# Output projection as seven quarter products of the Strassen-Winograd form

### What does this kernel compute?

```python
mix = sigmoid(gate_a) * (oa @ w_up_hgrn) + sigmoid(gate_b) * (ob @ w_up_attn)   # 512 x 1024
x = x + mix @ w_o                                                               # w_o: 1024 x 1024, the change is here
hm = rms_norm(x, mlp_norm_g)
x = x + square(relu(hm @ w_mlp_in)) @ w_mlp_out                                 # hidden width 4096
return rms_norm(x, final_norm_g)
```

### What does the change do?

With M the mix and W the weights of the output projection, both cut into two by two quarters (tokens by features, features by output columns), the product is taken as seven quarter products in place of eight: "11", "12" and "22" are quarters of W as loaded, "x" and "y" start as the two slabs of the "21" quarter and take the sums. The eight slabs become 14 virtual ones, two for each product, with 12 matmuls each where a slab had 24. GpSimd issues four pairs of adding DMAs that turn "x" and "y" into W sums in SBUF, VectorE makes four sums of quarters of the mix, ScalarE and VectorE split these, and each product is added to y with its sign, one product to two quarters. Ten slabs are loaded in one go into the space of hTh and hTl when the last gate product is done. The banks of three products keep what an earlier product left in them and add onto it. In `sums`, GpSimd issues s1 + r22 ahead of the wait for an output split when it is -1. The transposes behind the projection take six banks together in place of five, in another order of banks.

```diff
+        wq = {k: [place(f"wq{k}{c}", at_[c], SLAB) for c in range(2)]
+              for k, at_ in (("11", (48, 52)), ("22", (56, 60)), ("x", (64, 68)), ("12", (72, 76)), ("y", (80.5, 199.5)))}
+        WO_FORM = ("11", "x", "12", "x", "y", "22", "x")
+        WO_SLAB = {"11": 0, "12": 2, "x": 4, "y": 4, "22": 6}
+        wm = [place(f"wm{i}", 169 + 4 * i, SLAB) for i in range(3)]
+        wsh = [place(f"wsh{i}", at_, SLAB, F32R) for i, at_ in enumerate((145, 104, 113, 117))]
+        wsl = [place(f"wsl{i}", at_, SLAB, F32R) for i, at_ in enumerate((149, 108, 121, 125))]
...
+        plan = PLAN[:n_wo] + [("wo", v) for v in range(14)]
+        NV = len(plan)
...
+        LO_PART[n_wo + 7] = LO_PART[n_wo + 13] = None
...
+        WO_BANKS = ((4, 5), (6, 7), (0, 1), (4, 5), (4, 5), (2, 3), (6, 7))
+        for p, banks in enumerate(WO_BANKS):
+            at_ = []
+            for b in banks:
+                if b < 4:
+                    at_.append((b, PRO + proj_use[b]))
+                    proj_use[b] += 1
+                else:
+                    at_.append(take(b))
+            tiles[n_wo + 2 * p] = tiles[n_wo + 2 * p + 1] = at_
...
-        MLP_K = [4, 0, 5, 6, 7, 1, 2, 3]
+        MLP_K = [4, 0, 5, 1, 2, 3, 6, 7]
...
+        def source(n):
+            if not n_wo <= n < NV:
+                return raw[n % SLOTS], (raw_in[n % SLOTS], raw_loads(n))
+            p, c = (n - n_wo) // 2, (n - n_wo) % 2
+            return wq[WO_FORM[p]][c], (wq_in[WO_FORM[p]] if p in (0, 2, 5) else ws_in[p], 32)
...
+        def mix_part(t, k_, r_):
+            return t[:, 4 * k_:4 * k_ + 4, 256 * r_:256 * r_ + 256]
+        def four(t):
+            return t[:, :].rearrange("p (k t) -> p k t", k=4)
+        wo_h = [mix_part(mxh3, 0, 0), four(wsh[0]), mix_part(mxh3, 1, 0), four(wsh[1]), four(wsh[2]), four(wsh[3]), mix_part(mxh3, 1, 1)]
+        wo_l = [mix_part(mxl3, 0, 0), four(wsl[0]), mix_part(mxl3, 1, 0), four(wsl[1]), four(wsl[2]), four(wsl[3]), mix_part(mxl3, 1, 1)]
...
-            for n in range(SLOTS, NPLAN):
+            for n in range(SLOTS, n_wo):
                 load(n)
+            b, u = tiles[n_gb + 7][0]
+            sp.wait_ge(full[b], u + 1)
+            for k in ("11", "x", "22", "y", "12"):
+                for c in range(2):
+                    sp.dma_start(wq[k][c][:, :], slabs[n_wo + WO_SLAB[k] + c]).then_inc(wq_in[k], 16)
             for m in range(4):
-                load(NPLAN + m)
-            b, u = tiles[n_wo + 7][-1]
+                n = NV + m
+                sp.wait_ge(*split_done(max(v for v in range(n_wo) if v % SLOTS == n % SLOTS)))
+                sp.dma_start(raw[n % SLOTS][:, :], slabs[NPLAN + m]).then_inc(raw_in[n % SLOTS], 16)
+            b, u = wo_tile(6, 1)
             sp.wait_ge(full[b], u + 1)
...
+            def wo_sum(to, of, signal):
+                for c in range(2):
+                    pool.dma_start(wq[to][c][:, :], wq[of][c][:, :], accum_op=ALU.add).then_inc(signal, 16)
+            pool.wait_ge(wq_in["x"], 32)
+            pool.wait_ge(wq_in["22"], 32)
+            wo_sum("x", "22", ws_in[1])
+            pool.wait_ge(wq_in["11"], 32)
+            pool.wait_ge(wq_in["y"], 32)
+            wo_sum("y", "11", ws_in[4])
+            pool.wait_ge(*split_done(n_wo + 3))
+            wo_sum("x", "11", ws_in[3])
+            pool.wait_ge(wq_in["12"], 32)
+            pool.wait_ge(*split_done(n_wo + 7))
+            wo_sum("x", "12", ws_in[6])
...
                 add_into(r21, r11, us_in[3])
-                pool.wait_ge(lo_done, NLO + out_op(order(it).index(0), it))
-                add_into(br["12"], br["22"], ds_in[2])
+                if it >= 0:
+                    pool.wait_ge(lo_done, NLO + out_op(order(it).index(0), it))
+                    add_into(br["12"], br["22"], ds_in[2])
                 pool.wait_ge(sl_in[1], it * 16 + 32)
                 pool.wait_ge(raw_in[ring(3)], raw_count(3, it + 1))
                 add_into(s1, r22, us_in[1])
+                if it < 0:
+                    pool.wait_ge(lo_done, NLO + out_op(order(it).index(0), it))
+                    add_into(br["12"], br["22"], ds_in[2])
                 pool.wait_ge(lo_done, NLO + out_op(3, it))
                 pool.wait_ge(ds_in[2], it * 16 + 32)
...
+            def mix_hi(i, of, scale=1.0):
+                act.wait_ge(S["wm_done"], i + 1)
+                act.activation(wsh[i][:, :], of[:, :], ACT.Copy, scale=scale).then_inc(S["wsh_done"], 1)
+            def wo_mix(n, p):
+                if (n, p) == (n_wo - 2, 2):
+                    mix_hi(0, wm[0])
+                if (n, p) == (n_wo, 3):
+                    mix_hi(1, wm[1], -1.0)
+                if (n, p) == (n_wo + 1, 2):
+                    mix_hi(2, wm[2])
+                if (n, p) == (n_wo + 1, 3):
+                    mix_hi(3, wm[0])
...
-                if kind == "wo" and j % 4 == 3:
-                    half = j // 4
-                    if half == 0 and p == 0:
-                        dve.wait_ge(y_in, 16)
-                    b, u = tiles[n][p]
-                    wait_full((b, u))
-                    yy = y3[:, p, half * 512:(half + 1) * 512]
-
-                    dve.scalar_tensor_tensor(out=yy, in0=bank[b][:, :], scalar=0.5, in1=yy,
-                                             op0=ALU.mult, op1=ALU.add).then_inc(free[b], 1)
+                if kind == "wo":
+                    wo_evict(j, p)
+            def y_add(p, q, r_, c, sign, after):
+                wait_full(wo_tile(p, q))
+                yy = y3[:, 2 * r_ + q, 512 * c:512 * c + 512]
+                if after:
+                    dve.wait_ge(S["wy_done"], after)
+                return dve.scalar_tensor_tensor(out=yy, in0=bank[wo_tile(p, q)[0]][:, :], scalar=0.5 * sign, in1=yy,
+                                                op0=ALU.mult, op1=ALU.add)
+            def wo_evict(v, p):
+                q = p // 2
+                if p % 2 == 0:
+                    return
+                if v == 3:
+                    dve.wait_ge(y_in, 16)
+                    y_add(0, q, 0, 0, 1.0, 0).then_inc(free[WO_BANKS[0][q]], 1)
+                if v == 4:
+                    y_add(1, q, 1, 1, -1.0, 0).then_inc(free[WO_BANKS[1][q]], 1)
+                if v == 5:
+                    dve.wait_ge(free[WO_BANKS[0][q]], wo_tile(0, q)[1] + 1)
+                    y_add(2, q, 0, 0, 1.0, 0).then_inc(free[WO_BANKS[2][q]], 1)
+                if v == 7:
+                    y_add(3, q, 1, 0, 1.0, 0).then_inc(free[WO_BANKS[3][q]], 1)
+                    if q:
+                        lo(n_wo + 7 + AHEAD)
+                if v == 9:
+                    dve.wait_ge(free[WO_BANKS[1][q]], wo_tile(1, q)[1] + 1)
+                    y_add(4, q, 1, 1, -1.0, 0).then_inc(S["wy_done"], 1)
+                    y_add(4, q, 0, 1, -1.0, 0).then_inc(free[WO_BANKS[4][q]], 1)
+                if v == 11:
+                    dve.wait_ge(free[WO_BANKS[4][q]], wo_tile(4, q)[1] + 1)
+                    y_add(5, q, 0, 1, -1.0, 0).then_inc(free[WO_BANKS[5][q]], 1)
+                if v == 13:
+                    dve.wait_ge(free[WO_BANKS[3][q]], wo_tile(3, q)[1] + 1)
+                    dve.wait_ge(S["wy_done"], 2)
+                    y_add(6, q, 1, 0, 1.0, 0).then_inc(free[WO_BANKS[6][q]], 1)
+                    if q:
+                        lo(n_wo + 13 + AHEAD)
+            def mix_sum(i, to, a_, b_, op):
+                dve.tensor_tensor(four(to), a_, b_, op).then_inc(S["wm_done"], 1)
+            def mix_lo(i, of, sign=1.0):
+                dve.wait_ge(S["wsh_done"], i + 1)
+                dve.scalar_tensor_tensor(out=wsl[i][:, :], in0=of[:, :], scalar=sign, in1=wsh[i][:, :].bitcast(F32),
+                                         op0=ALU.mult, op1=ALU.subtract).then_inc(S["wsl_done"], 1)
+            def wo_mix(n, p):
+                v = n - n_wo
+                if (v, p) == (-2, 0):
+                    dve.wait_ge(S["mix_done"], 4)
+                    mix_sum(0, wm[0], mix_part(tha3, 0, 0), mix_part(tha3, 0, 1), ALU.subtract)
+                if (v, p) == (-1, 0):
+                    mix_lo(0, wm[0])
+                if (v, p) == (0, 0):
+                    dve.wait_ge(S["mix_done"], 8)
+                    dve.wait_ge(S["wm_done"], 1)
+                    mix_sum(1, wm[1], four(wm[0]), mix_part(tha3, 1, 1), ALU.add)
+                if (v, p) == (0, 1):
+                    mix_sum(2, wm[2], mix_part(tha3, 1, 1), mix_part(tha3, 0, 1), ALU.subtract)
+                if (v, p) == (1, 0):
+                    dve.wait_ge(S["wm_done"], 2)
+                    dve.wait_ge(S["wsl_done"], 1)
+                    mix_sum(3, wm[0], four(wm[1]), mix_part(tha3, 1, 0), ALU.subtract)
+                if (v, p) == (2, 0):
+                    mix_lo(1, wm[1], -1.0)
+                if (v, p) == (3, 0):
+                    mix_lo(2, wm[2])
+                if (v, p) == (4, 0):
+                    mix_lo(3, wm[0])
...
+            def wo_part(p, q, k, wh, wl):
```

(94 more changed lines are left out.)

### Where does the old version spend its time?

How to read it: one execution, slowest core, us unless ns; L and a number is a source line. 1 busy time by engine, 2 the same in 40 slices (tenths; PEclk the granted TensorE clock), 3 DMA queues, 4 the chain that set the end, 5 groups by cost and what they waited for, 6 DMA issues and landing times.

```text
span 728.2 us, 11265 instructions
## 1 busy us (share of the span) xinstructions
PE 709.6 (97%) x4006; PEld 618.7 (85%) x4006; DVE 536.2 (74%) x820; ACT 414.7 (57%) x643; POOL 163.1 (22%) x203
## 2 busy tenths in 40 slices
PE   5999999999999999999999999999999999999995
PEld 4788878888888888888888889899898989898984
DVE  4676997777896754327534798888879797979994
ACT  6463555867754666544313675657475656666562
POOL 5421241112211456500001513102020111102012
PEclk9999999999999999999999999999999999999999
DMA  7456123544897554122622979999999999999432
GB/s 301 152 98 156 59 87 87 113 122 113 213 234 184 136 125 122 37 69 70 231 87 78 297 145 287 219 283 203 274 219 253 237 248 239 237 233 249 108 59 115
DMA packets 41838, 123.44 MB, mean 170 GB/s; under 512 B 3880, under 2 KB 6088, under 8 KB 41800
## 3 DMA queue, kind: packets, MB, share of 16 engines
q1 hardware_dynamic: 28256, 78.82, 31.4%
q0 software_dynamic: 10800, 39.33, 29.9%
q10 hardware_dynamic: 2744, 4.78, 2.9%
HBM read 79.92 MB, written 3.67 MB: 115 GB/s over the span
## 4 chain that ended last, share of the span: by engine, by line
PE 86%; DMA 6%; issue 2%; ACT 2%; DVE 1%; SPq 1%; POOL 0%; POOLq 0%; ACTq 0%; DVEq 0%
PE bank L1816 11%; PE bank L1818 11%; PE bank L1817 11%; PE bank L1862 9%; PE bank L1866 8%; PE bank L1863 8%; PE bank L2106 6%; PE bank L2105 6%; PE bank L2103 6%; PE bank L2049 2%; PE bank L1824 2%; DMA s<-s 2%; PE bank L1957 2%; DMA raw<-slabs 2%; DMA s<-raw 1%
## 5 line engine op out<-in xcount | busy, mean ns | idle before, releaser
L828 ACT CAST whi<-raw 128x1024 fp32r<-128x1024 f32 x58 | 60.3, 1042 | 41.3 <-PE bank L1818 40.7
L1862 PE MATMUL bank<-hTh,whi 128*128 128x512 f32 x192 | 78.0, 406 | 1.0 <-DVE hTl L1274 1.0
L1816 PE MATMUL bank<-whi,ah 128*128 128x512 f32 x196 | 76.7, 391 | 0.5 <-DVE wlo L1593 0.5
L1817 PE MATMUL bank<-wlo,ah 128*128 128x512 f32 x196 | 76.3, 389 | 0.0
L1818 PE MATMUL bank<-whi,al 128*128 128x512 f32 x196 | 76.3, 389 | 0.0
L1866 PE MATMUL bank<-hTl,whi 128*128 128x512 f32 x192 | 75.1, 391 | 0.0
L1863 PE MATMUL bank<-hTh,wlo 128*128 128x512 f32 x192 | 74.9, 390 | 0.0
L2103 PE MATMUL bank<-hTh,whi 128*128 128x256 f32 x224 | 63.5, 283 | 0.0
L2105 PE MATMUL bank<-hTh,wlo 128*128 128x256 f32 x224 | 63.4, 283 | 0.0
L2106 PE MATMUL bank<-hTl,whi 128*128 128x256 f32 x224 | 63.4, 283 | 0.0
L1593 DVE TENSOR_TENSOR wlo<-br,whi 128x1024 fp32r<-128x1024 f32 x46 | 56.1, 1221 | 8.5 <-ACT whi L1068 8.4
(11 more groups left out here) (279 smaller groups left out, 1968.6 us busy)
## 6 DMA issues: line engine op xcount, KB each, us to landing
raw<-slabs SPq DMA_DIRECT2D x87, 512.0 KB, 4.5
br<-slabs SPq DMA_DIRECT2D x32, 512.0 KB, 5.3
wlo<-raw POOLq DMA_DIRECT2D x23, 512.0 KB, 5.1
s<-slabs SPq DMA_DIRECT2D x21, 512.0 KB, 4.2
br<-br POOLq DMA_DIRECT2D x21, 512.0 KB, 5.8
s<-s POOLq DMA_DIRECT2D x14, 512.0 KB, 6.7
raw<-raw POOLq DMA_DIRECT2D x7, 512.0 KB, 6.5
s<-raw POOLq DMA_DIRECT2D x7, 512.0 KB, 5.7
```

Of the source, the lines that this page charges most:

```text
L828: act.copy(whi[s][:, :], raw[s][:, :]).then_inc(hi_done, 1)
L1816: pe.matmul(dst, lh, rh, start=start, stop=False)
L1817: pe.matmul(dst, lh, rl, start=False, stop=False)
L1862: pe.matmul(dst, wh[:, k, c0:c0 + P], hi_[:, k, t0:T], start=k == 0, stop=False)
```

### How long did it take before?

| | |
|---|---|
| median of 3 runs | 729.94 us |
| profiled execution | 729.89 us, span 728.2 us |
| PE busy | 709.6 us (97%), 4006 matmuls |
| DVE busy | 536.2 us (74%) |
| ACT busy | 414.7 us (57%) |
| POOL busy | 163.1 us (22%) |
| granted TensorE clock | 0.998 of full speed |
| moved by DMA | 123.44 MB |

### What did the forecast say?

The prediction took TensorE to bound the kernel in the output projection: 5.4 us saved less 1.5 us lost gives 3.9 us, so 729.9 - 3.9 = 726.0 us, range 724.2 to 729.0 us.

### What happened to the run time?

Slower: a run takes 0.56% more time than it did.

The changed kernel takes 734.11 us (median of 4 runs, 733.46 to 734.52) against 730.0 us before in the same comparison: ratio 1.0056, 95% interval 1.0044 to 1.0068. It is 4.1 us slower, where 3.9 us faster was forecast. The profiled execution has a span of 732.8 us (728.2 us before).

What follows compares the result with a forecast made beforehand.

Steps and rivals of the forecast that it cites:

- The saving: Output projection: 168 matmuls where 192 stood take away 24 x 0.225 = 5.4 us, all on the path.
- the landing of the first weight sum: Output projection: adding DMAs of 5.7 to 6.7 us behind ten slab loads land near 350 us; TensorE wants it at 357 us.
- the load of y: Output projection: starts at 353.7 us, takes 9.1 us, shares queues with adding DMAs; VectorE wants y at about 361 us.
- the third sum: Output projection: the sum of "x" and "11" for the fourth product starts near 353 us, wanted at 368 us.
- its way to the other side: Output projection: y and weight sums 5 us later, TensorE still 6 us or more, about 731 us; slower had chance 0.06.
- The term for VectorE: Output projection: VectorE, almost full at 35.4 us, falls behind at y; TensorE loses about 1.5 us in the second half.

### Why was the prediction wrong?

- **The saving was right.** The step said that 24 matmuls of 0.225 us, 5.4 us, leave the path. With the four weight sums left out and all else in place, the output projection took 40.3 us in place of 43.5 us: 5.4 us saved and 2.1 us lost. The whole kernel took 725.67 us against 730.34 us, 4.7 us less. The 1.4 us beyond the stage's 3.3 us are not explained; the profiles of all kernels have between 332.0 and 333.1 us behind the stage, and the kernel before has the longest.
- **The step that failed is the landing of the first weight sum.** It was put at 350 us, from adding DMAs of 5.7 to 6.7 us. It landed at 355.75 us, 14.5 us after its issue. Those durations came from elsewhere in the kernel. The step counted the ten slab loads of the projection, but not what else was in the queues: the four slab loads of the MLP, issued at 335.6 us right behind the ten, and a second pair of sums. With all 16 DMA engines full, loads moved at 419 GB/s and adding DMAs at 209 GB/s. By these rates 14 loads and 4 adds take until about 360 us, an estimate, and the second pair landed at 360.5 us. The Trainium skill, "DMA: Bandwidth & Descriptors", section "Issuing engines are not separate DMA queues", states that DMAs started by different engines all run on the same 16 DMA engines and interleave; the trace agrees, as GpSimd's sum landed 9.9 us after its issue in place of 14.5 us once loads of SyncE's queue were held back.
- **The main cause of the measured outcome is that the four early loads of the MLP share the DMA engines with the weight sums.** With the same four loads held back until the third weight sum had landed, and nothing else changed, the kernel took 728.54 us, ratio 0.9985 (0.9975 to 0.9994) to the kernel before, where the changed kernel has 1.0056. Held back only until the first sum had landed, they met the load of y, which took 15.1 us, and the third sum ("x" plus "11", for the fourth product), which took 12.0 us, and the time was 733.6 us: the stall moved with the loads. With the first weight sum alone left out it was 729.94 us.
- **A late sum held up more than its own product.** The prediction named this as its way to the other side, with sums 5 us late, 6 us of standstill and 731 us, and gave a slower kernel a chance of 0.06. The first sum was 5.8 us late and the standstills came to 6.5 us; the price was short by 3 us. ScalarE and VectorE work in program order, so everything behind the split of the first sum came late: the fourth of the 14 virtual slabs by 3.7 us on TensorE, the third sum, expected at 353 us, issued at 364.95 us, and the load of y, expected at 353.7 us, at 359.9 us. The load of y was not slow here: it took 8.1 us. But it does slow a sum beside it: with three sums of the mix left out the third sum was issued 3 us sooner, ran beside nearly all of the load of y, and took 11.3 us.
- **The clock was not in the sum.** After TensorE had stood still for 3.5 us its matmuls took 0.43 us each in place of 0.227 us until 368.5 us, and cost 1.7 us more. The granted clock from 365 to 368 us is 0.50, that is 1.2 GHz in place of 2.4 GHz. The Trainium skill, "TensorE: Matmul & The Clock Gate", section "Wait — 56ns, not 53.3ns?", gives 426.7 ns from start to start at 512 columns for the lower clock; the trace agrees, with 0.42 to 0.43 us behind the first of them.
- **The term for VectorE was about right.** It was expected to fall behind and cost 1.5 us. With no weight sums 2.1 us are lost, at a wait for an add to y, in a stretch in which VectorE has no gap. Its load is not the cause of the rest: with three sums of the mix and their splits taken out, six operations of 1.2 us, the kernel took 734.36 us.
- **A smaller part is the serial use of one buffer.** The prediction had the third sum start near 353 us. Even with the loads out of the way it is issued only near 360 us, when the slab it overwrites has been split, and the stage loses 2.9 us more than without sums. With no weight sums at all VectorE starts that split only at 358.77 us. How much another buffer for the sum would return wasn't tried.
- The other order of the first MLP block's weight sums on GpSimd plays no part that shows: with the old order the kernel took 734.23 us.

In one sum for the stage: 5.4 us saved, 9.6 us lost, of which about 4.6 us go to the early MLP loads, 2.9 us to the third sum's chain and 2.1 us to VectorE (9.6, 5.0 and 2.1 us lost in the changed kernel, with the loads held back until the third sum had landed, and without sums; each part holds its share of the half clock). The net is 4.2 us of the span's 4.6 us; the stage also began 0.6 us later, and what follows it was 0.25 us shorter; both are within the scatter of single profiles (the stage begins between 351.1 and 352.3 us in the eight of them, and 332.0 to 333.1 us follow it).

### What carries over to other kernels?

When a stage is made shorter by sums that DMAs make, count the content of the queues at full rate, prefetches (loads issued ahead of their use) for the next stage included, and do not take a landing time from a place where the queues were emptier. A prefetch that isn't wanted for 50 us can wait on the semaphore of the transfer that is wanted now; look then at what it meets at its new place. And where engines work in program order, price a late operand by all that stands behind its first reader.

### What did the runs show of the hardware?

Adding DMAs within SBUF moved 209 GB/s with all DMA engines full, half of the 419 GB/s of plain slab loads; a 512 KB addition took as much of the engines as two loads.

Short pauses cost clock as well. After waits of 1.9 us (for the third sum, with the MLP loads held back until it had landed) and 2.3 us (first sum left out) eight or nine matmuls ran at 0.43 us, with a granted clock of 0.54 and 0.50, in the second case only from the fourth matmul behind the pause on; after waits of 1.7 us, in the changed kernel at 383.5 us and in the one without sums at 375.7 us, none did. So the 1.9 us stall cost 2.05 us of gap and 1.7 us of slow matmuls, 3.8 us.
